# Attention stage of a two-block layer kernel: when the weight ring reloads, where projection passes are woven between rotations, and how VectorE's selection and remainders are divided

## The edit

Five edits. SyncE reloads a ring slot once the last pass of the tile that used it is done, where it first waited for that tile to be emptied and stored. The 32 woven steps of the rotations are spread differently: 2 steps after each of rotations 6 to 10 and 6 after the last, where there were 4 after each of 6 to 9 and none after the last two. VectorE empties the third and fourth woven tile later, and computes the second hidden layer's gate and the compressed values one rotation earlier. The selection's five operations over 128x2048 elements become ten over 128x1024, one an item, over ten items. The remainders of the next weights are subtracted one item after a tile's end (the last one two items after), no longer in the item in which the tile is emptied.

```diff
@@ sync
             for n in range(W):
                 u = k.loaded
-                while u < START["in3", 1] + RING and (k.used[u - RING][1] <= n if k.used[u - RING][0] is in3.filled else n >= 2):
+                while u < START["in3", 1] + RING and (k.used[u - RING][1] <= n + 1 if k.used[u - RING][0] is in3.filled else n >= 2):
                     u += 1
                 load_weights(k, sp, u)
                 sp.wait_ge(in3.emptied["v"], n + 1)
@@ tensor
             for i in range(12):
                 swap(i)
-                weave((3, 3, 2, 3, 3, 2, 4, 4, 4, 4, 0, 0)[i])
+                weave((3, 3, 2, 3, 3, 2, 2, 2, 2, 2, 2, 6)[i])
@@ vector
                 if i == 7:
-                    shift_woven(2)
                     gate_hidden(0)
                 if i == 8:
                     take_compressed(0)
                 if i == 9:
-                    shift_woven(3)
+                    gate_hidden(1)
+                    shift_woven(2)
                 if i == 10:
-                    gate_hidden(1)
-                if i == 11:
                     take_compressed(1)
+            shift_woven(3)
@@ vector
             def select(n):
 
+                part = slice(4 * (n % 2), 4 * (n % 2) + 4)
+                gt, eq = greater[:, part], equal[:, part]
                 if n == 0:
                     v.wait_ge(t_mm, of_item[place["probs", nt - 1, 0]][0] + 1)
-                    step(v.tensor_tensor(four_d(greater), bi, bj, ALU.is_gt))
-                elif n == 1:
-                    step(v.tensor_tensor(four_d(equal), bi, bj, ALU.is_equal))
-                elif n == 2:
-                    step(v.tensor_tensor(equal, equal, cst("earlier").unsqueeze(1).to_broadcast((P, 8, 256)), ALU.mult))
-                elif n == 3:
-                    step(v.tensor_tensor(greater, greater, equal, ALU.add))
-                elif n == 4:
-                    step(v.tensor_reduce(rank, four_d(greater), AX, ALU.add))
+                if n < 2:
+                    step(v.tensor_tensor(four_d(gt), bi[:, part], bj[:, part], ALU.is_gt))
+                elif n < 4:
+                    step(v.tensor_tensor(four_d(eq), bi[:, part], bj[:, part], ALU.is_equal))
+                elif n < 6:
+                    step(v.tensor_tensor(eq, eq, cst("earlier").unsqueeze(1).to_broadcast((P, 4, 256)), ALU.mult))
+                elif n < 8:
+                    step(v.tensor_tensor(gt, gt, eq, ALU.add))
+                else:
+                    step(v.tensor_reduce(rank[:, part], four_d(gt), AX, ALU.add))
+                if n == 9:
                     v.tensor_scalar(sel, rank, 7.5, NEG, ALU.is_gt, ALU.mult).then_inc(sel_ready, 1)
@@ vector
-            chosen = {place["sel", t, j]: n for n, (t, j) in enumerate(((1, 0), (1, 1), (1, 2), (2, 0), (2, 1)))}
+            chosen = {place["sel", (n + 3) // 4, (n + 3) % 4]: n for n in range(10)}
@@ vector
                 if i == FIRST - 1:
                     pieces.lower_ahead(v, BEFORE)
+                for n in ends_tile.get(i - 1, ()):
+                    pieces.lower_ahead(v, n + 1)
+                    if n == W - 1:
+                        k.later_pieces.lower(v, 1)
+                for n in ends_tile.get(i - 2, ()):
+                    if n == W - 1:
+                        k.later_pieces.lower(v, 2)
                 for n in ends_tile.get(i, ()):
                     shift_woven(n)
-                    pieces.lower_ahead(v, n + 1)
-                    if n == W - 1:
-                        k.later_pieces.lower(v, 2)
```

## What the kernel has to compute

```python
def hybrid_layer(x, norm_g, w_in, ...):
    h = rms_norm_2(x, norm_g)
    proj = h @ w_in
    (q, kc, vc, ks, vs, kw, vw, gl, g_nsa, rwkv_in, g_rwkv) = _split(proj, IN_SIZES)
    o_nsa = nsa_mixer(q, kc, vc, ks, vs, kw, vw, gl, ...)
    ...

def nsa_mixer(...):
    k_cmp = compress_blocks(kvh(kc), pos_k, w1_k, w2_k)   # silu(flat @ w1) @ w2
    v_cmp = compress_blocks(kvh(vc), pos_v, w1_v, w2_v)
    p_cmp = masked_softmax(s_cmp, ...)
    imp = jnp.einsum('bgrsc,cj->bgsj', p_cmp, cmp_to_sel_matrix(n_cmp, n_sel))
    ...
    _, sel_idx = lax.top_k(imp, top_n)
    q_rot = partial_rope(qh, pos)
    ...                                                    # selected blocks, window
    o = g[..., 0:1] * o_cmp + g[..., 1:2] * unblock(o_sel) + g[..., 2:3] * unblock(o_win)
```

## Where the time went without the edit

| | before |
|---|---|
| median of 3 runs | 2782.28 us (2778.04 to 2783.93) |
| profiled execution | 2780.89 us, span 2779.1 us |
| mean granted TensorE clock | 0.979 |
| TensorE (PE) busy | 2640.7 us, 95% |
| VectorE (DVE) busy | 1431.7 us, 52% |
| ScalarE (ACT) busy | 1043.8 us, 38% |
| GpSimd (POOL) busy | 399.4 us, 14% |

### Its profile

The page is one execution under the profiler, slowest core; times in us unless marked ns, Lnnn a source line. Parts: engine busy times, 40 slices in busy tenths (PEclk is TensorE's granted clock), DMA queues, the critical chain, the costliest instruction groups (busy, mean ns, idle before and its releaser), DMA issues. The chain is left out here.

```text
span 2779.1 us, 43689 instructions
## 1 busy us (share of the span) xinstructions
PE 2640.7 (95%) x18134; PEld 2079.2 (75%) x18134; DVE 1431.7 (52%) x2287; ACT 1043.8 (38%) x1911; POOL 399.4 (14%) x351
## 2 busy tenths in 40 slices
PE   7999999999899999999999998989998999899988
PEld 4887777778678888888888777766776677788866
DVE  7355443335666333464334675345566546556765
ACT  2142223323345432354334444324444545344321
POOL 3311111100000000000000000111111100456544
PEclk9999999999999999999999999989999999999989
DMA  4200111134322222222222224431011242100032
GB/s 149 86 31 31 46 50 65 65 125 173 130 76 91 93 105 92 91 91 94 104 91 106 76 77 168 171 121 46 28 46 44 82 179 99 40 19 19 3 128 100
DMA packets 45941, 238.36 MB, mean 86 GB/s; under 512 B 4273, under 2 KB 4401, under 8 KB 24241
## 3 DMA queue, kind: packets, MB, share of 16 engines
q1 hardware_dynamic: 37968, 209.35, 21.1%
q10 hardware_dynamic: 7776, 26.22, 2.5%
HBM read 205.40 MB, written 30.15 MB: 85 GB/s over the span
## 5 line engine op out<-in xcount | busy, mean ns | idle before, releaser
L355 PE MATMUL ps<-parts,parts 128*128 128x512 f32 (+2 forms) x7896 | 1814.5, 390 | 40.3 <-DVE parts L676 13.0
L355 PEld LDWEIGHTS ps<-parts,parts 128*128 128x128 f32 x7896 | 1452.3, 190 | 395.0 <-issue 43.9
L336 DVE TENSOR_TENSOR parts<-ring,parts 128x1024 fp32r<-128x1024 f32 x240 | 296.9, 1241 | 272.8 <-ACT parts L320 271.9
L320 ACT CAST parts<-ring 128x1024 fp32r<-128x1024 f32 x240 | 249.4, 1043 | 200.4 <-PE ps L355 137.3
L336 POOL TENSOR_TENSOR parts<-ring,parts 128x1024 fp32r<-128x1024 f32 x64 | 159.5, 2498 | 475.9 <-DVE parts L320 475.9
L1875 POOL TENSOR_TENSOR phase_data<-phase_data,stream 128x512 f32<-128x512 f32 x12 | 16.8, 1402 | 1267.1 <-PE ps L1414 1267.1
L714 DVE TENSOR_TENSOR_SCAN stream<-stream 128x513 f32<-128x513 f32 (+3 forms) x96 | 93.6, 975 | 194.9 <-ACT stream L623 194.6
L1118 DVE TENSOR_TENSOR parts<-phase_data,parts 128x512 fp32r<-128x512 f32 (+1 forms) x110 | 76.9, 700 | 183.7 <-ACT parts L1049 169.6
L1600 ACT ACTIVATE stream<-stream,phase_data 128x640 f32<-128x640 f32 (+7 forms) x128 | 93.5, 731 | 105.5 <-DVE phase_data L1803 105.0
L320 DVE CAST parts<-ring 128x1024 fp32r<-128x1024 f32 x64 | 57.1, 903 | 78.4 <-PE ps L355 66.8
L1178 DVE TENSOR_TENSOR phase_data<-phase_data,ps 128x512 f32<-128x512 f32 x48 | 33.0, 687 | 119.0 <-PE ps L355 119.0
(11 more groups left out here) (321 smaller groups left out, 3003.8 us busy)
## 6 DMA issues: line engine op xcount, KB each, us to landing
ring<-in_weights SPq DMA_DIRECT2D x159, 1024.0 KB, 4.9
raw_keep<-phase_scratch SPq DMA_DIRECT2D x21, 256.0 KB, 2.0
normed<-gates_keep ACTq DMA_DIRECT2D x1, 4096.0 KB, 14.2
stream<-in_xT ACTq DMA_DIRECT2D x2, 2048.0 KB, 9.3
x_keep<-stream ACTq DMA_DIRECT2D x1, 4096.0 KB, 13.3
h_keep<-parts SPq DMA_DIRECT2D x1, 4096.0 KB, 18.0
parts<-h_keep SPq DMA_DIRECT2D x1, 4096.0 KB, 16.1
out_T<-stream SPq DMA_DIRECT2D x16, 256.0 KB, 2.1
```

The lines of the kernel that those rows point to most:

```text
L320: cast(self.hi(p), self.whole(p)).then_inc(self.k.hi_ready, 1)
L336: g.tensor_tensor(self.lo(p), self.whole(p), self.hi(p).bitcast(F32), ALU.subtract).then_inc(self.k.lo_ready, 1)
L355: last = pe.matmul(out, a, b, start=i == 0 and a is ah and b is bh, stop=i == len(pairs) - 1 and a is al)
```

## Expected

TensorE, busy 95% of the span, sets the pace, so time is won only where it idles or runs at the lower clock. 6.5 + 4 + 4 + 3 = 17.5 us, from 2782.3 to about 2765 us, range 2754 to 2778.

## Measured

Change in run time: -1.1%.

| | before | changed |
|---|---|---|
| median of 4 runs | 2780.86 us (2778.04 to 2783.93) | 2751.87 us (2749.20 to 2754.06) |
| span of the profiled execution | 2779.1 us | 2752.3 us |
| mean granted TensorE clock | 0.979 | 0.984 |

The ratio is 0.9894, 95% interval 0.9881 to 0.9908: 29 us or 1.1% faster.

The account below looks back on a forecast made before the run.

Parts of the forecast that it names:

- remainders moved by one item ... nothing counted: Where a tile is emptied: moved remainders relieve VectorE but are still two tiles ahead of use; no gain counted.
- The rotations: 6.5 us forecast: Rotations: three TensorE waits removed for 8.0 us, less 1.5 us for emptying the third tile later; 6.5 us won.
- The three waits (3.03, 2.59 and 2.42 us): Rotations: TensorE idle for the third tile's weights, the compression's second product and the last rotated keys; all to go.
- 1.5 us had been set aside: Rotations: 1.5 us taken back because the third tile is emptied later, just before the fourth starts.
- the step that gave the reload the whole 3.03 us: Rotations: earlier reload brings the third tile's weights before TensorE finishes the first hidden layer, removing the 3.03 us wait.
- The clock after the rotations: 4 us forecast: 16 us after the last two gaps, clock 0.55, about 7 us lost; denser TensorE wins 4 us despite small new waits.
- The selection: 7 us forecast: Around the selection: halved operations win 4 us of 4.07 and 3.17 us waits, plus 3 us from the lower clock.
- The strongest way to the other side: Items with smaller selection steps or later remainders: 27 maskings held back 0.5 us each, rotations' gain eaten; about 2789 us; slower 0.07.

## Review

### Why the prediction was right in direction and too small

**The main cause.** The kernel became 29 us faster (2780.9 to 2751.9 us), and the largest part of that comes from one edit: VectorE subtracts the remainders of the next projection weights one item later (a float32 weight is split into a rounded part and a remainder; an item is one step of the attention). With this edit alone the attention stage was 18.7 us shorter, two thirds of the whole change's 28.9 us. The kernel took 2763.7 us against 2779.0 us, by its ratio 13.3 us less (8.6 to 17.8), which is about half of the whole kernel's gain; the stage's share is the one to go by, since the code behind the stage varies by 5 us between profiles. Each subtraction takes VectorE 1.22 us. It stood between the emptying of a finished tile (0.74 us) and the masking of the next scores, and TensorE may not write further scores before the masking has read the last ones. One item later it stands behind a masking and with no emptying ahead of it, and at one item after another the wait it made is gone or shorter (2.17 us became 0.83). With the subtractions left in their new place and a reduction of 1.21 us that nobody reads put in the old one, the waits came back at the same items (2.08, 1.46 and 1.34 us, where the kernel before had 2.17, 1.55 and 1.44 us), and the stage grew by 21.5 us, with 18 reductions against 17 moved subtractions.

**The step that failed: "remainders moved by one item ... nothing counted".** This is the term that was put at nothing, and it measured 18.7 us of the stage. The prediction said that VectorE is relieved where a tile is emptied, but went on only to who reads the remainder: TensorE, two tiles later, so no wait ends there. That is true, and it would hold for an engine with nothing behind the operation. What stands behind it in VectorE's own order, the masking of the next scores, the prediction asked of the selection and not of the remainders. The trace of before held the answer: from 1883.6 to 2028.4 us, a stretch of items ahead of the selection, TensorE was idle for 9.6 us in 144.8 us, 6.4 us of it in four waits on the masking and on the copy behind it (2.17, 1.55, 1.44 and 1.27 us). In the changed kernel the same items take 137.8 us, with 2.7 us idle. The prediction counted waits in the rotations and at the selection (2.4 us and more) and left out the small ones that repeat at tile ends, and the wait of 2.30 us near the stage's end, where two subtractions (2.94 us) stood in a row.

**The rotations: 6.5 us forecast, 4.8 us measured.** The three waits (3.03, 2.59 and 2.42 us) went, as forecast. But 2.52 us came back as a wait of the second hidden layer for its inputs: with two woven steps after a rotation where there were four, TensorE has four steps less ahead of it (estimated at 12 matmuls 0.23 us apart, 2.8 us) and arrives before VectorE has prepared them. The preparing itself took longer, 5.75 us instead of 3.82:

```profile
1816.64 3.82 DVE L1686 TENSOR_TENSOR phase_data<-stream,constants 128x504 f32<-128x504 f32 x4
```

```profile
1813.14 1.49 POOL L1882 TENSOR_TENSOR phase_data<-phase_data,stream 128x512 f32<-128x512 f32 x1 [8.11 <-PE ps L1414]
1813.41 5.75 DVE L1686 TENSOR_TENSOR phase_data<-stream,constants 128x504 f32<-128x504 f32 x4
1815.39 2.08 POOL L1882 TENSOR_TENSOR phase_data<-phase_data,stream 128x512 f32<-128x512 f32 x1 [0.76 <-PE ps L1414]
```

In the kernel before (first) no GpSimd operation ran beside these four operations and each took 1.0 us; in the changed kernel (second) two of them took 2.0 us, each with one of GpSimd's multiplications beside it for over 1.1 us. No run separates this from its other causes. A further 0.97 us is the emptying of the third tile, for which 1.5 us had been set aside. With the earlier reload alone taken back out of the changed kernel, the rotations were as short but for 0.3 us: TensorE then waited 2.81 us for the third tile's weights and not at all for the second hidden layer. So the step that gave the reload the whole 3.03 us had the wait right and the gain wrong; the idle time only moved to the next thing that VectorE had to finish.

**The clock after the rotations: 4 us forecast, 2.1 us measured.** The 2.1 us are what the first items became shorter by, up to 1883.6 us of the kernel before (first) and the same item of the changed kernel:

```profile
1846.78:1883.59 36.81, 34.13 (x216) 0.81 0.19 69
```

```profile
1842.38:1877.07 34.69, 30.48 (x217) 0.95 0.37 137
```

TensorE was busy for 3.6 us less there, since the clock rose from 0.81 to 0.95, but idle for 1.5 us more. The part that failed is this wait. The fourth woven tile now ends just before the first scores, and the ring's next three reloads start 0.1 us after these scores, where they started 6.7 us ahead of them. ScalarE's cast then waits for the data, and TensorE waits 2.09 us for the fifth tile's weights, where it waited 0.72 us. With the rotations' edit alone that wait was 2.84 us and these items were no shorter than before; the earlier reload is worth 2.3 us of the stage in all, 2.0 of them by easing this. Rotations and clock together brought 6.9 us (4.8 and 2.1), where the prediction had 10.5. The separate runs give 5.5 us (3.2 and 2.3); the kernel with the rotations' edit alone lost 1.5 us to the lower clock behind a wait that the remainders' edit mostly removes.

**The selection: 7 us forecast, 3.3 us measured.** Idle time and clock together, the selection's ten halves shortened the stage by 3.3 us alone (4.4 us in the part where they are) and 3.5 us beside the other edits (3.8 us there); alone, the run times could not tell it from nothing (ratio 0.9987 to 1.0006). Its waits of 4.07 and 3.17 us were only in part its own: with the selection whole and the remainders moved they fell to 2.59 and 2.02 us. An emptying of 0.69 us and a subtraction of 1.56 us stood on the same item as the selection's operation of 2.28 us. The prediction gave both waits, and the low clock behind them, to that one operation. In the changed kernel they are 1.52 and 0.83 us and the 40 us around them run at full clock.

**The sum.** The parts measured one by one (18.7, 3.3, 3.2 and 2.3 us) make 27.5 of the 28.9 us. Two of them hold a loss of about 1.5 us to the lower clock at a place that their edits don't touch, so that the edits help or hinder each other by no more than the profiles scatter. The forecast's 17.5 us were two errors of opposite sign, about 8.7 us too much for rotations, clock and selection, and the missing 18.7 us; that it missed its range (2754 to 2778 us) by only 2 us is the luck of their offsetting.

**The strongest way to the other side** was that later remainders and smaller selection steps would hold back maskings that had been free, for 2789 us. It named the right mechanism with the wrong sign: what VectorE does ahead of the masking does decide, but the subtraction moved from a crowded item to one with room. Its sum does not come out either: 27 items at 0.5 us are 13.5 us, from 2782.3 to 2796 us if nothing is won; 2789 us needs some 7 us won elsewhere, which it does not name.

**Idle time and clock.** Of the stage's 28.9 us, 19.2 us are idle time and 9.7 us are matmuls no longer run at the lower clock. Before, the woven matmuls that followed a wait of 3.03 us started 0.43 us apart and later 0.23 us apart. By the Trainium skill, page "TensorE: Matmul & The Clock Gate", section "Wait — 56ns, not 53.3ns?", matmuls of 512 columns start 426.7 ns apart at the lower level and 215.7 ns apart at the higher; the trace's two spacings agree with it to within some 0.02 us.

The Trainium skill, page "Perfetto Trace Analysis", section "Optimizing Scalar/DVE Operations", says that if the scalar or vector engine is not saturated but causes bubbles elsewhere, "breaking up instructions may allow work to be completed sooner". Here breaking up was worth 3.3 us of the stage, and changing the place of whole operations 18.7 us.

### What to carry to other kernels

For an operation on a helper engine, ask two things: who waits for its result, and what stands behind it in its own engine's order. An engine busy half of the time can still hold up the bottleneck at certain items, where two long operations meet ahead of the one that releases it; list the small repeated waits by what VectorE did just before each. When filler work is respread, check that the transfers which start at its end still land before their next use.

### What the runs showed of the hardware beyond that

The lower clock did not follow the length of the wait ahead of it. After waits of 2.59 and 2.42 us within 5 us of one another it was 0.55 over 16 us. With the remainders moved alone, a wait of 2.59 us at the selection was followed by 10 us at 1.00, and the next one, of 2.02 us and 19 us later, by 10 us at 0.83. A wait of 2.17 us at the same item of three kernels was followed by 5 us at 1.00 in the kernel before, and at 0.66 with the rotations or the selection alone. So gaps of 2 to 3 us can cost more than themselves, but not always do, and the same gap can cost 1.5 us in one kernel and nothing in another.

Next to GpSimd's multiplications, VectorE's additions of 128x504 elements took 1.7 to 2.0 us where they had one beside them for 0.9 to 1.3 us, and 1.0 us with none or under 0.2 us; but some with 0.7 to 1.0 us of it beside them also took 1.0 us.

The code behind the stage, the same in all kernels, took 534.9 to 539.9 us in the profiles: 538.1 us before, 539.9 us in the changed kernel, 535.0 us with the work added. The difference goes with the clock in several stretches, one of them 80 us long from 120 us behind the stage's end, here in the kernel with the work added and in the kernel before:

```profile
2352.41:2432.41 80.00, 70.52 (x1250) 0.98 0.10 35
```

```profile
2361.01:2441.01 80.00, 71.33 (x1218) 0.94 0.10 35
```

Why the same matmuls are granted 0.94 in one profile and 0.98 in another stays open. Such differences are most of why the added work cost 21.5 us in its stage but 15.3 us by the run times: behind the stage that kernel took 4.9 us less than the changed one. An edit of 3 us is better read from the stage's own length, and there only to about 1.5 us, as the 2.17 us wait shows.
